# A decoder layer on eight cores: sample attention with the query stationary, all convolution taps on VectorE, diagonals on ScalarE, two homes for split weights

### What does this kernel compute?

```python
D_MODEL = 1024; SEQ = 1024; DEC_BATCH = 8; DEC_SEQ = 8; PAST_LEN = 2048; PAGE_SIZE = 128
N_HEADS = 8; QK_NOPE = 64; QK_ROPE = 32; V_HEAD = 64; Q_LORA = 384; KV_LORA = 256
D_CONV = 512; CONV_WIDTH = 31; N_MEM = 256

def token_mixer(h, pos, past_c, past_pe, conv_buf, p):
    ...
    c_new = rms_norm(c_raw, p['g_kv_a'])
    pe_new = rope(pe_raw, pos)
    q_lat = jnp.einsum('bshn,lhn->bshl', q_nope, p['w_uk'])
    ...
        c_keys = jnp.concatenate([past_c, c_new], axis=1)       # the samples: 2048 past + 8 new
        pe_keys = jnp.concatenate([past_pe, pe_new], axis=1)
    o_lat = mla_attend(q_lat, q_pe, c_keys, pe_keys, pos)       # softmax(q_lat.c + q_pe.pe) . c
    attn = jnp.einsum('bshl,lhv->bshv', o_lat, p['w_uv']).reshape(B, S, D_ATTN)
    u = glu_a * jax.nn.sigmoid(glu_b)
    cv, new_buf = causal_dwconv(u, conv_buf, p['w_dw'], p['b_dw'])   # 31 taps on 512 channels
    cv = jax.nn.silu(layer_norm(cv, p['g_cln'], p['b_cln']))
    out = jnp.concatenate([attn, cv], axis=-1) @ p['w_out']
    return out, c_new, pe_new, new_buf

def mem_kv(mem, p):
    m = rms_norm(mem, p['g_mem'])
    k = (m @ p['w_xk']).reshape(B, N, X_HEADS, X_HEAD_DIM)
    v = (m @ p['w_xv']).reshape(B, N, X_HEADS, X_HEAD_DIM)
    return k, v
```

### What does the change do?

- The past scores and the new tokens' scores take the 64 query columns as stationary weights and move the gathered latents, 512 columns at a time, the two halves of the past in the two halves of the output partitions. The gathered latents are laid out by position instead of by column group. The softmax runs along the free axis, with one maximum per row; a matrix "swap" exchanges the two halves for the maximum and the sum. The probabilities are then transposed (eight 128 x 128) and are the stationary operand against the gathered rows; the result is divided, and turned back by four products with the identity and the swap.
- VectorE does all four channels of all 31 taps (124 operations instead of 62), and the centering and scaling of the convolution's norm. ScalarE's 62 products and GpSimd's 30 additions are gone.
- The gain of the far columns (8 operations of 128 x 864) goes from VectorE to ScalarE.
- The maximum over a head's eight key tiles is one reduction instead of three steps; the diagonal that spreads it is made by ScalarE in two operations.
- The high and low parts of the memory's weights have two buffers in turn instead of one, GpSimd makes nearly all low parts, and each product of a pair of heads with the values is cut in two halves, one a head.
- Keys of pair 0 and 1 are expanded one after the other in four banks, ahead of the values; PSUM banks of values and rotary keys are dealt out anew. The inverse root of the latents' groups is made ahead of the far columns' one.

```diff
@@ weights' parts
-            if n <= MEM_MIX:
-                return w_hi, w_lo, n - 1
+            if n < MEM_MIX:
+                return (past_hi, past_lo, n - 2 if n > 1 else None) if n % 2 else (w_hi, w_lo, n - 2 if n > 0 else None)
@@ TensorE
+            def past_scores():
...
+                for b in range(2):
+                    name = f"past_s{b}"
+                    fill(name, 6 + b)
+                    for l in range(KC):
+                        for half, rows in enumerate((LOWER, UPPER)):
+                            at = l * P + (2 * half + b) * 4 * PARTS
+                            nc.tensor.matmul(acc(name, 0, 512, rows).rearrange("p (a c) -> p a c", a=PAGES), q_lat[:, l, :],
+                                             lat_t[:, :, at:at + 4 * PARTS], start=l == 0, stop=False)
+                    for i in range(4):
+                        for half, rows in enumerate((LOWER, UPPER)):
+                            at = KC * P + (2 * half + b) * PARTS
+                            to = acc(name, 0, 512, rows).rearrange("p (a t c) -> p a t c", a=PAGES, t=4)[:, :, i, :]
+                            mm = nc.tensor.matmul(to, q_rope4[:, i, :], lat_t[:, :, at:at + PARTS], start=False, stop=i == 3)
+                    mm.then_inc(full(name), 1)
...
-            def past_scores():
...
-                for t in range(PER_ROW):
...
-                    if t % 4 == 0:
-
-                        nc.tensor.matmul(acc(name, t % 8 * R, 4 * R), lat_t[:, :, KC * PER_ROW + t // 4],
-                                         q_rope4[:, :, :].rearrange("p i r -> p (i r)"), start=True, stop=False)
-                    for l in range(KC):
-                        mm = nc.tensor.matmul(acc(name, t % 8 * R, R), lat_t[:, :, l * PER_ROW + t], q_lat[:, l, :], start=False,
-                                              stop=t % 4 == 3 and l == KC - 1)
...
+            def attend_past():
...
+                for t in range(PER_ROW // 2):
+                    for half, rows in enumerate((LOWER, UPPER)):
+                        at = (t + half * PER_ROW // 2) * KV_LORA
+                        nc.tensor.matmul(acc("o_past", 0, KV_LORA, rows), probs_t[:, t, rows], past[:, at:at + KV_LORA],
+                                         start=t == 0, stop=half == 1 and t == PER_ROW // 2 - 1)
...
             expand_keys(0)
+            expand_keys(1)
             new_scores()
...
+            values(0)
+            values(1)
+            swap_tops()
+            values(2)
             scores(0)
-            expand_keys(1)
...
+            values(3)
+            turn_probs()
             turn_top(0)
+            values(4)
+            attend_past()
+            total_past()
+            values(5)
+            values(6)
+            turn_past_out()
+            values(7)
+            past_out()
             memory(0)
             for hd in range(HEADS):
...
-                if hd % 2 == 0 and hd >= 2:
+                if hd >= 2:
...
-                    attend(hd // 2 - 1)
+                    attend(hd // 2 - 1, hd % 2)
@@ ScalarE
                 nc.scalar.activation(x_sum[:, 0:FAR] if k == 0 else far_sq[:, k % 2, :], far[:, k, :], ACT.Square
                                      ).then_inc(sem("far_squared"), 1)
+                act.wait_ge(sem("far_squared"), k + 1)
+                nc.scalar.activation(far[:, k, :], far[:, k, :], ACT.Identity, scale=vec("g_pre_mix", k)
+                                     ).then_inc(sem("h_far"), 1)
...
+            def top_diagonal(hd):
+                wait_freed(act, f"top{hd}")
+                if hd > 0:
+                    wait_filled(act, f"tops{hd - 1}")
+                for i in range(2):
+                    nc.scalar.activation(top_diag[:, i, :], ident[0:HALF_Q, 0:HALF_Q], ACT.Identity, scale=top2[:, i:i + 1]
+                                         ).then_inc(sem("top_diag_made"), 1)
@@ VectorE
-                    for k in range(KU_DVE):
+                    for k in range(KU):
...
-            taps(0, 2)
+            taps(0)
             query_in(1)
-            far_gain(0)
+            taps(1)
+            query_in(2)
+            far_add(1)
             taps(2)
-            query_in(2)
-            taps(3, 2)
             key_in(0, 2)
-            far_gain(1)
-            taps(5)
+            taps(3)
             key_in(1, 2)
             query_scale()
-            far_gain(2)
-            far_gain(3)
-            taps(6, 2)
+            far_add(2)
+            taps(4)
+            far_add(3)
+            taps(5, 2)
+            far_add(4)
...
-            taps(8, 2)
-            far_gain(6)
-            taps(10)
-            far_gain(7)
-            taps(11, 4)
+            taps(7, 2)
+            far_add(6)
+            taps(9)
+            far_add(7)
+            taps(10, 4)
...
+            reciprocal(c_inv[:, :], c_inv[:, :], "c_total", "c_inverted")
             reciprocal(far_rstd[:, :], far_rstd[:, :], "far_total", "inverted")
-            reciprocal(c_inv[:, :], c_inv[:, :], "c_total", "c_inverted")
...
-                tops, at = halves[1], s[:, hd % SLOTS, :, :]
-                nc.vector.tensor_tensor(tops, at[:, 0:4, :], at[:, 4:8, :], ALU.max).then_inc(sem("tops_folded"), 1)
...
+                nc.vector.tensor_reduce(top1[:, :], s[:, hd % SLOTS, :, :].rearrange("p t q -> p q t"), AX_X, ALU.max
+                                        ).then_inc(sem("top1_found"), 1)
```

More of the change, by code:

```diff
@@ L392, in rotary_far @@
                     at, width = CHUNKS[i]
-                    mm = nc.tensor.matmul(acc(f"key2_{i}", 0, width, rows), weights(PE_UNIT)[:, k, 64:128],
+                    mm = nc.tensor.matmul(acc("key2_far", 0, width, rows), weights(PE_UNIT)[:, k, 64:128],
                                           far[:, k, at:at + width], start=k == 0, stop=k == KD - 1)
-                    if k == KD - 1:
-                        mm.then_inc(full(f"key2_{i}"), 1)
+                if k == KD - 1:
+                    mm.then_inc(full("key2_far"), 1)
             def groups_total():
                 pe.wait_ge(sem("c_summed"), 1)
-                fill("c_total", 7)
+                fill("c_total", 6)
                 for weight, of in ((ones, c_sq[:, 0, :]), (eps_ones, x_sum)):
@@ L429, in _ @@
             for k in range(KD // 2, KD):
[L430 removed]
+                mm = nc.tensor.matmul(acc("key2_near", 0, NEAR, UPPER), weights(PE_UNIT)[:, k, 64:128], h[:, k, :],
                                       start=k == 0, stop=k == KD - 1)
[L432 to L433 removed]
+            mm.then_inc(full("key2_near"), 1)
+            last_of_unit[PE_UNIT] = "key2_near"
+            past_scores()
             def memory(n, bank=MEM_BANK, between=None):
@@ new lines, in new_scores, with swap_tops, turn_probs @@
+                nc.tensor.matmul(to, q_rope4[:, 2, :], new_rope[:, :], start=False, stop=True).then_inc(full("s_new"), 1)
+            def swap_tops():
+                pe.wait_ge(sem("s_own_top"), 1)
+                fill("s_top", 5)
+                nc.tensor.matmul(acc("s_top", 0, 1), swap[:, :], s_own[:, :], start=True, stop=True).then_inc(full("s_top"), 1)
+            def turn_probs():
+                for b in range(2):
+                    wait_freed(pe, f"past_s{b}")
+                pe.wait_ge(sem("s_exped"), 1)
+                for b in range(2):
+                    name = f"probs{b}"
+                    fill(name, 6 + b)
+                    for t in range(4):
+                        mm = nc.tensor.transpose(acc(name, t * P, P), probs[:, (4 * b + t) * P:(4 * b + t + 1) * P], ident[:, :])
+                    mm.then_inc(full(name), 1)
+                fill("new_probs", 5)
+                nc.tensor.transpose(acc("new_probs", 0, R, slice(0, DEC_S)), probs[LOWER, PER_ROW // 2 * P:], ident[0:R, 0:R]
+                                    ).then_inc(full("new_probs"), 1)
@@ new lines, in attend_past @@
+            def attend_past():
+                for name in ("probs0", "probs1", "new_probs", "new_rows"):
+                    wait_freed(pe, name)
+                pe.wait_ge(sem("gathered"), 16)
+                fill("o_past", 6)
+                for t in range(PER_ROW // 2):
[3 more added lines that the diff above has]
+                                         start=t == 0, stop=half == 1 and t == PER_ROW // 2 - 1)
+                nc.tensor.matmul(acc("o_past", 0, KV_LORA, LOWER), new_probs_t[:, :], new_rows[:, :], start=False, stop=True
+                                 ).then_inc(full("o_past"), 1)
@@ new lines, in total_past, with turn_past_out @@
+            def total_past():
+                pe.wait_ge(sem("s_den_made"), 1)
+                fill("s_den", 7)
+                for i, both in enumerate((ident, swap)):
+                    mm = nc.tensor.matmul(acc("s_den", 0, 1), both[:, :], s_den[:, :], start=i == 0, stop=i == 1)
+                mm.then_inc(full("s_den"), 1)
+            def turn_past_out():
+                wait_freed(pe, "o_past")
+                fill("o_lat", 6)
```

(49 more changed lines are left out.)

390 lines of the change are left out of this document (152 added, 238 removed).

### Where does the old version spend its time?

How to read it: one execution, slowest core, us unless ns; L and a number is a source line. 1 busy time by engine, 2 the same in 40 slices (tenths; PEclk the granted TensorE clock), 3 DMA queues, 4 the chain that set the end, 5 groups by cost and what they waited for, 6 DMA issues and landing times.

```text
span 452.7 us, 7572 instructions; the slowest of 8 cores (444.7 to 452.7 us)
## 1 busy us (share of the span) xinstructions
PE 417.7 (92%) x2999; PEld 370.9 (82%) x2999; DVE 233.5 (52%) x505; ACT 147.6 (33%) x321; POOL 124.5 (27%) x124
## 2 busy tenths in 40 slices
PE   6999989699898979898879999999999999999993
PEld 5998754289355966767769999999999999999993
DVE  2337997993173662747732633560657655540003
ACT  2317352223667622336255422415221111110120
POOL 0201598602055872656722010002010000000101
PEclk9799997965999897989989999999999999999998
DMA  7989953690001141111315997307688888885871
GB/s 192 329 237 322 330 199 82 204 321 10 1 0 48 48 71 48 46 48 47 95 48 190 298 358 273 94 1 249 218 262 275 286 288 274 280 287 204 265 257 51
DMA packets 26498, 80.74 MB, mean 178 GB/s; under 512 B 5792, under 2 KB 7936, under 8 KB 25952
## 3 DMA queue, kind: packets, MB, share of 16 engines
q1 hardware_dynamic: 25552, 75.81, 52.3%
q0 software_dynamic: 912, 4.46, 3.3%
HBM read 79.11 MB, written 1.14 MB: 177 GB/s over the span
## 4 chain that ended last, share of the span: by engine, by line
PE 75%; DVE 16%; issue 3%; POOL 2%; ACT 2%; DMA 1%; SPq 0%; DVEq 0%; POOLq 0%; ACTq 0%
PE ps L284 31%; PE ps L787 9%; PE ps L464 5%; PE ps L475 4%; PE ps L493 3%; PE ps L448 3%; PE ps L327 3%; PE ps L524 2%; DVE cv L1209 2%; PE ps L572 2%; PE ps L596 2%; PE ps L706 2%; POOL w_lo L261 2%; PE ps L736 2%; DMA near<-in_near_t 1%
## 5 line engine op out<-in xcount | busy, mean ns | idle before, releaser
L284 PE MATMUL ps<-h,ring 128*128 128x138 f32 (+2 forms) x976 | 120.5, 286 | 0.5 <-issue 0.4
L284 PEld LDWEIGHTS ps<-h,ring 128*128 128x128 f32 x976 | 119.5, 192 | 1.2 <-issue 0.6
L1583 POOL TENSOR_TENSOR cv<-cv,tap_part 128x336 f32<-128x336 f32 x30 | 33.1, 1105 | 72.5 <-ACT tap_part L847 71.3
L787 PE MATMUL ps<-hid,ring 128*128 128x136 f32 x352 | 41.0, 279 | 0.0
L787 PEld LDWEIGHTS ps<-hid,ring 128*128 128x128 f32 x352 | 40.9, 190 | 0.0
L1662 POOL TENSOR_TENSOR sq<-sq 128x138 f32<-128x138 f32 (+1 forms) x18 | 9.1, 507 | 102.8 <-ACT sq L1000 102.8
L1079 DVE RECIPROCAL inv_root<-root 128x138 f32<-128x138 f32 (+1 forms) x4 | 4.1, 1013 | 57.6 <-ACT root L798 57.6
L261 POOL TENSOR_TENSOR w_lo<-ring,w_hi 128x1024 fp32r<-128x1024 f32 x10 | 23.6, 2361 | 26.7 <-ACT w_hi L937 26.7
L1065 ACT ACTIVATE act_g<-fconv 128x128 f32<-128x128 f32 (+1 forms) x44 | 9.0, 251 | 62.3 <-DVE fconv L1537 62.3
L327 PE MATMUL ps<-far,ring 128*128 128x432 f32 x64 | 26.7, 576 | 2.2 <-DVE far L1105 2.2
L1209 DVE SCALAR_TENSOR_TENSOR cv<-u,vecs,cv 128x168 f32<-128x168 f32 x60 | 26.3, 503 | 0.0
(11 more groups left out here) (270 smaller groups left out, 807.9 us busy)
## 6 DMA issues: line engine op xcount, KB each, us to landing
ring<-in_units SPq DMA_DIRECT2D x122, 512.0 KB, 5.6
far<-in_far_t SPq DMA_DIRECT2D x8, 432.0 KB, 11.4
mem_v<-in_mem_t SPq DMA_DIRECT2D x1, 1024.0 KB
xk_s<-in_cache_k_t SPq DMA_DIRECT2D x1, 1024.0 KB, 9.6
xv_s<-in_cache_v_t SPq DMA_DIRECT2D x1, 1024.0 KB, 12.3
near<-in_near_t SPq DMA_DIRECT2D x4, 168.0 KB, 5.6
causal<-in_causal SPq DMA_DIRECT2D x1, 520.0 KB, 8.0
ring<-in_units SPq DMA_DIRECT2D x2, 256.0 KB, 4.3
```

The lines of the kernel that those rows point to most:

```text
L284: mm = nc.tensor.matmul(acc(name, 0, width), w[:, k, :], src[:, k, at:at + width], start=k == order[0], stop=k == order[-1])
L787: mm = nc.tensor.matmul(acc(name, 0, OUT), weights(DOWN_AT + n)[:, b, :], hid[:, k, :], start=k == 0, stop=k == KF - 1)
L1583: nc.gpsimd.tensor_tensor(cv[:, SHARED, :], cv[:, SHARED, :], tap_part[:, w % 3, :, :], ALU.add).then_inc(sem("pool_tapped"), 1)
```

### How fast was the old version?

| what | value |
|---|---|
| median of three runs | 454.91 us |
| the profiled execution | 454.58 us |
| its span on the slowest core (core 1) | 452.7 us |
| TensorE matmuls busy | 417.7 us, 92% |
| VectorE busy | 233.5 us, 52% |
| ScalarE busy | 147.6 us, 33% |
| GpSimd busy | 124.5 us, 27% |
| shares of the chain that ended last | TensorE 75%, VectorE 16%, issue 3%, GpSimd 2%, ScalarE 2%, DMA 1% |
| HBM read | 79.11 MB |

### What did the forecast say?

TensorE was taken to bound the attention stage only in part, slow narrow work, split weights and VectorE holding it otherwise. Terms -10 - 1 - 12 + 6 + 3 = -14 took 455 to 441 us, leaned to 438; 8 in 10 between 426 and 449.

### Did it help?

The edit saved 5.6% of the run time.

| | before | after |
|---|---|---|
| median of four runs | 454.77 us (454.23 to 455.77) | 429.39 us (428.06 to 430.0) |
| ratio | | 0.9436, 95% interval 0.9407 to 0.9465 |
| span of the slowest core | 452.7 us | 428.1 us |
| TensorE busy / not busy in it | 417.7 / 35.0 us | 395.5 / 32.6 us |
| VectorE, ScalarE, GpSimd busy | 233.5, 147.6, 124.5 us | 241.1, 138.8, 90.6 us |

The account below looks back on a forecast made before the run.

Parts of the forecast that it names:

- the lean at the end: Ahead of the past scores: the latents' inverse is made ahead of the far one, so 441 us was lowered to 438 us.
- 3 lost: Between past scores and the third head: VectorE's remaining further taps add 3 us of waits, TensorE mostly having its own work.
- Past scores, forecast 10 us saved: Past scores: about 18.5 us at half the clock before; new form worth 10 us at half clock; 10 us saved.
- The sample's value product, forecast 1 us saved: Sample's value product: 7.5 us falls to about half; transposes, swaps and denominator give most back; 1 us saved.
- Waits of the heads, forecast 12 us back from the low split and the maxima: Chain from 110 to 265 us: 14 us on GpSimd's low split and VectorE's maxima and diagonals, 12 us of it back.
- VectorE ahead of the latents, forecast 6 us lost: Ahead of the latent norm, where VectorE is the chain: about 24 more taps cost 6 us after the gains leave.
- The way to the other side: VectorE becomes the chain from 60 us to the third head, its 26 net extra us nearly whole: 459 us; slower 0.08.

### Why was the prediction right, and which steps of it missed?

The forecast was faster, at 438 us between 426 and 449 us; measured were 429.4 us. Sign and range held, the middle was 8.6 us too high. That it came so near is in part luck, for two errors went against each other: the stretch ahead of the past scores was forecast 6 us longer (3 with the lean at the end) and became 8.3 us shorter; the heads with the sample's value product were forecast 10 us shorter (12 and 1 saved, 3 lost) and became 5.1 us shorter.

**The main cause.** Two parts of the change carry most of the 25.4 us. With the old, narrow past scores put back alone the changed kernel took 440.0 and 442.8 us, 12.0 us more in the middle. With one buffer for the split weights put back alone it took 441.1 us, 11.7 us more. A smaller one is the work taken from VectorE ahead of the past scores: with the far columns' gain put back there it took 432.1 us, 2.7 us more. These undoings need not add up, and the new past scores alone, put into the kernel before, brought only 7.0 us, because TensorE then waited 6.0 us for ScalarE at the old order and came out of it at half the clock (0.50 for the next 5.5 us).

**Past scores, forecast 10 us saved: near in size, wrong in its cause.** They fell from 18.4 to 5.8 us, 12.6 us. The forecast took the old ones as narrow work at half the clock, from a window that begins at 104 us. But from 95 to 98 us the clock was 1.00 with the same products, and a group of 16 narrow records takes 3.6 us at either clock; and with the same narrow products on stationary columns that lie side by side, instead of 36 numbers apart, it takes 1.7 us, at the full clock. One load of 128 by 128 stationary float32 numbers went from 332 to 192 ns. So the larger part of this gain is the layout of the gathered latents, and only some 3 us of TensorE time (8.9 to 5.8 us) are the stationary query. The half clock was rather something that came with the stepped form: there it fell from 1.00 to 0.50 though TensorE had not waited, and 16 records of the key expansion behind took 9.42 us; with packed columns it stayed at 1.00 and they took 7.09 us.

The Trainium skill, "SBUF — State Buffer", section "Door 1: The DMA port swizzle (why [64,N] ≈ [32,N])", says that SBUF is read in lines of 16 bytes and that accesses which cross to a new line each time pay for it, so that float32 may be stepped by 4 for free. By that rule a step of 36 numbers, 144 bytes, pays at every column; the 332 against 192 ns agree. The Trainium skill, "TensorEngine Tiling (Array Packing)", section "When to Use Tiling", names the swap of stationary and streaming sides with column tiling for a free dimension of 64 or less. By that guidance the swap should pay with 64 query columns; the fall from 8.9 to 5.8 us agrees in sign.

**The sample's value product, forecast 1 us saved: right.** Before, the products, the sum and its spreading took 8.4 us (152.5 to 160.9 us). After, the product and the sums take 5.1 us (116.6 to 121.7 us), the transposes ahead and the turning behind add some 2 us.

**Waits of the heads, forecast 12 us back from the low split and the maxima: half of it did not come.** The 6.4 us that TensorE had waited for GpSimd's low split did go. The maxima's waits did not: 6.9 us for VectorE's lowering and 1.8 us for its diagonals before, 7.7, 3.7 and 3.5 us for VectorE's lowering, its reduction and ScalarE's diagonals after. Three maximum steps took 1068, 532 and 368 ns, 1968 in all, and the one reduction takes 2086 ns, so that VectorE gained no time by it; and with the diagonals back on VectorE the kernel took 430.6 us, no difference that its interval separates. The second buffer was worth more than its waits: with one buffer TensorE waited 11.8 us for low parts, its waits in all grew by 6 us (the median of eight cores), and, having waited, it ran at a lower clock (0.57 behind a wait of 4.40 us), so that the same products kept it busy 6 us longer. All heads together gained 5.1 us, of which 1.7 us are the key expansion, 8.9 us before, half of it at a low clock, and 7.1 after. VectorE's further taps stand in the same stretch, where it is busy 89.5 instead of 67.8 us; that these ate the rest is argued from the waits, not shown by a run.

**VectorE ahead of the latents, forecast 6 us lost: this is the step that failed.** The stretch up to the first past score gained 8.3 us. The price of a tap was read as 515 ns and multiplied by 62, 32 us for all and 12 us for the 24 that stand ahead of the latents, less 6 us for the gains. But that mean held the waits of a few taps beside GpSimd: four of them took 6.25 us, where eight of the same kind took 2.51 us ten microseconds later, and with twice the taps moved to VectorE the group beside GpSimd took 6.84 us. All 120 recorded taps after are busy 46.3 us, 60 before 26.3 us: 20 us more, and in the kernel before, with the taps moved alone, 15.5 us more and the kernel 2.1 us faster, at 452.7 us. Ahead of the latents' inverse the trace has 28 taps before and 52 after, 15.4 and 20.8 us: 24 more taps cost 5.4 us, not 12. Off VectorE's list there went 5.8 us of gains, 2.4 us of the memory's scaling (4.03 to 1.67 us), 0.6 us of additions, and the inverse of the far columns, 2.8 us, which now stands behind the latents' one. Together that is 6.2 us, and the latents' inverse was spread 6.6 us earlier (83.78 and 90.38 us). Most of the rest of the 8.3 us is TensorE's: after its wait of 3.7 us it made the eight records ahead of the past scores in 2.42 us; the changed kernel with the narrow past scores put back, where that wait is 0.4 us, makes them in 1.35 us.

With the gain alone back on VectorE, TensorE waited 4.3 us for a far tile and spread the inverses 4.1 us later. The order of the two inverses was seen in the forecast and brought it from 441 to 438 us. No run isolates this last.

The Trainium skill, "SBUF — State Buffer", section "SBUF: two separate sides", says that VectorE, with two SBUF inputs, and a GpSimd operation that reads SBUF take one pair of ports in turn, each for a whole instruction. The four taps at 6.25 us and the low split at 5.37 us beside twelve taps (2.36 us without them), in the kernel with one buffer, agree with that.

**The way to the other side** was that VectorE, with all taps, becomes the chain. It did: VectorE's share of the chain rose from 16% to 25% and it is full from 64 to 112 us. It cost little, because the further taps kept it busy 20 us more and not 32, and TensorE's saved time still reached the end.

### What carries over to other kernels?

Look at the address step of a stationary operand before blaming its shape or the clock: compare the mean of its weight loads with that of another load of the same shape in the same trace. Take the price of work that moves to another engine from rows where that engine is alone, for a mean beside a busy GpSimd holds waits that need not grow with the work, or that go away with the move. A second buffer for a product between two engines can be worth far more than the waits that the profile shows, because a wait of TensorE can be paid again in its clock.

### What did the runs show of the hardware that was not expected?

- A load of 128 by 128 float32 stationary numbers took 332 ns with columns 144 bytes apart and 192 ns packed, and the narrow products behind it came every 0.226 and 0.108 us a record (3.61 and 1.73 us for 16). At clock 1.00 and 0.50 the stepped form kept the same pace.
- The granted clock fell without a wait. With the stepped stationary operand it went from 1.00 to 0.50 near 91 us, TensorE busy all the time from 84.2 us; with the packed one it stayed at 1.00 from 92 to 102 us.
- After TensorE had waited 6.0 us, the granted clock was 0.50 for the next 5.5 us: sixteen value records took 9.84 and not 7.13 us.
- In the changed kernel an addition of two halves on VectorE, 336 columns, took 2.54 us while GpSimd made a split, where one of 864 columns takes 1.05 us. Twelve taps beside another split took 3.73 us, 0.31 us each as always; there it was the split that grew, to 4.59 us from 2.36.
